# The inverse root of the second normalization moved behind the gate and up products, and all eleven chunk pairs made with seven products

**Profile.** How to read it: one execution, slowest core, us unless ns; L and a number is a source line. 1 busy time by engine, 2 the same in 40 slices (tenths; PEclk the granted TensorE clock), 3 DMA queues, 4 the chain that set the end, 5 groups by cost and what they waited for, 6 DMA issues and landing times.

```text
span 1258.3 us, 20883 instructions
## 1 busy us (share of the span) xinstructions
PE 1225.0 (97%) x8798; PEld 1215.2 (97%) x8798; DVE 748.6 (59%) x909; ACT 430.8 (34%) x599; POOL 655.3 (52%) x391
## 2 busy tenths in 40 slices
PE   7999999999999999998999999999999999999997
PEld 7999999999999999998999999999999999999997
DVE  6795798828645533349943232436443479997635
ACT  5613311425212222314433333444334443334221
POOL 2312112111222225513887787878887799898631
PEclk9999999999999999998999999999999999999998
DMA  9269522154153451113322152313222263214003
GB/s 328 90 148 173 112 87 73 52 124 161 55 182 123 149 174 50 43 43 98 141 70 77 60 171 69 95 44 101 85 86 70 92 250 137 103 53 152 34 27 112
DMA packets 141030, 135.03 MB, mean 107 GB/s; under 512 B 10480, under 2 KB 121200, under 8 KB 140944
## 3 DMA queue, kind: packets, MB, share of 16 engines
q1 hardware_dynamic: 139792, 133.74, 34.9%
q10 hardware_dynamic: 1152, 0.06, 0.1%
HBM read 97.94 MB, written 32.57 MB: 104 GB/s over the span
## 4 chain that ended last, share of the span: by engine, by line
PE 78%; DVE 13%; issue 4%; DMA 1%; ACT 1%; POOL 1%; SPq 0%; DVEq 0%; ACTq 0%; POOLq 0%
PE psum L724 32%; PE psum L954 30%; PE psum L1006 8%; PE psum L1034 4%; DVE acc L1613 2%; DVE S L1613 2%; DVE low_b L1613 1%; DVE low_a L1613 1%; PE psum L744 1%; DVE sc_a L1613 1%; DVE raw_a L1613 1%; DVE sc_b L1613 1%; DMA f_raw<-f_scratch 1%; DMA xs<-in_x_turned 1%; PE psum L836 1%
## 5 line engine op out<-in xcount | busy, mean ns | idle before, releaser
L1503 POOL TENSOR_TENSOR w_lo<-stage,w_hi 128x1024 fp32r<-128x1024 f32 (+1 forms) x50 | 121.3, 2427 | 427.8 <-ACT w_hi L1094 416.6
L954 PE MATMUL psum<-op_hi,w_hi 128*128 128x264 f32 x1064 | 216.8, 285 | 0.7 <-POOL w_lo L1542 0.4
L954 PE MATMUL psum<-op_hi,w_lo 128*128 128x264 f32 x1064 | 215.1, 283 | 0.0
L954 PEld LDWEIGHTS psum<-op_hi,w_hi 128*128 128x128 f32 x1064 | 164.4, 189 | 1.2 <-issue 0.6
L954 PEld LDWEIGHTS psum<-op_hi,w_lo 128*128 128x128 f32 x1064 | 165.1, 189 | 0.0
L724 PE MATMUL psum<-x_hi,w_hi 128*128 128x352 f32 x720 | 155.0, 324 | 1.1 <-DVE UP L1613 0.6
L724 PE MATMUL psum<-x_hi,w_lo 128*128 128x352 f32 x720 | 154.3, 323 | 0.0
L724 PE MATMUL psum<-x_lo,w_hi 128*128 128x352 f32 x720 | 154.3, 323 | 0.0
L954 PE MATMUL psum<-low_a,w_hi 128*128 128x264 f32 x684 | 138.9, 285 | 0.0
L724 PEld LDWEIGHTS psum<-x_hi,w_hi 128*128 128x128 f32 x720 | 121.5, 188 | 2.1 <-issue 1.0
L724 PEld LDWEIGHTS psum<-x_lo,w_hi 128*128 128x128 f32 x720 | 121.9, 188 | 0.0
(11 more groups left out here) (372 smaller groups left out, 2613.5 us busy)
## 6 DMA issues: line engine op xcount, KB each, us to landing
stage<-in_w_in SPq DMA_DIRECT2D x22, 512.0 KB, 4.2
stage<-in_w_ffn_up SPq DMA_DIRECT2D x22, 512.0 KB, 4.8
f_scratch<-gs SPq DMA_DIRECT2D x40, 264.0 KB, 2.1
f_raw<-f_scratch SPq DMA_DIRECT2D x5, 2112.0 KB, 8.2
pair_y<-in_w_ffn_gate SPq DMA_DIRECT2D x20, 512.0 KB, 5.2
stage<-in_w_ffn_down SPq DMA_DIRECT2D x10, 512.0 KB, 4.1
pair_y<-in_w_ffn_down SPq DMA_DIRECT2D x10, 512.0 KB, 4.3
xs<-in_x_turned SPq DMA_DIRECT2D x8, 528.0 KB, 7.5
```

The source lines that it names most:

```text
L954: mm = pe.matmul(out[:, b, :], w[:, slot, k * P:(k + 1) * P], x[:, b * HB:(b + 1) * HB], start=(first and k == 0 and step == 0), stop=(k = ...
L1503: pool.tensor_tensor(to[:, slot, 0:cols], stage[:, slot, 0:cols], hi[:, slot, 0:cols], ALU.subtract).then_inc(lo_ready, 1)
```

**Starting point.**

| what | before |
|---|---|
| time, median of 3 (range) | 1264.2 us (1260.16 to 1264.38) |
| the profiled execution: its time, its span | 1260.13 us, 1258.3 us |
| TensorE matmuls: busy, number | 1225.0 us (97%), 8798 |
| VectorE, ScalarE, GpSimd busy | 748.6, 430.8, 655.3 us |
| waits of TensorE at `down_first`, all | 4.4 + 0.2 us |
| waits of TensorE at the outputs of `down_out` | 5.2 us in 9 |

**Computes.**

```python
h = h + merged @ w_out                        # 1024 -> 1024, 1056 frames
n2 = rmsnorm(h, g_ffn)                        # h * rsqrt(mean(h*h) + eps) * g_ffn
h = h + (silu(n2 @ w_gate) * (n2 @ w_up)) @ w_down    # 1024 -> 2816 -> 1024
y = rmsnorm(h, g_final)
```

**Patch.** The eleventh pair is no longer made the plain way before the others: all eleven go through `pair`, and five groups, in place of four, through `down_out`. The plain end keeps two hidden tiles in place of four. The input of the pairs is now the hidden state times its gain, without the root. Its differences, high and low parts are made tile by tile while TensorE makes the output projection that they come from (`tile(T_OUT + n, ...)`), with the last of the eight tiles' parts behind it. The sums of squares and the spreading of the roots stand between products of the first pair. VectorE multiplies each quarter of a gate result by the root (`scale_gate`, or as it takes it), and once more before the up result is multiplied in (`f_scaled`): seven more multiplications of 128x528 for each of the eleven pairs.

```diff
-S_FFN, T_FFN = 44, 56
-S_DOWN, T_DOWN = 48, 60
-T_LAST = T_DOWN + 8
+T_LAST = T_OUT + 8
 HALF = T // 2
 HB = HALF // 2
 KH = KD // 2
 PIECE = KH * P
-N_GU = FCH - 1
+N_GU = FCH
 N_PAIR = 2 * N_GU
-GROUPS = (N_GU - 2) // 2
+GROUPS = (N_GU - 1) // 2
...
-            def sum_squares(i):
-                if i not in (4, 5, 6):
-                    return
-                if i == 4:
-                    pe.wait_ge(sq_used, KD - 1)
-                    pe.matmul(aux[:, 0, 0:TT], ones[:, :], zeros[:, 0:TT], start=True, stop=False, skip_group_check=True)
-                for tt in range(3 * (i - 4), 3 * (i - 3)):
-                    mm = pe.matmul(aux[0:tok(tt), 0, tt:tt + 1], sq_sum[:, tt * P:tt * P + tok(tt)], ones[:, 0:1],
-                                   start=False, stop=False, skip_group_check=True)
-                if i == 6:
-                    mm.then_inc(ss_turned, 1)
-            def spread_rows(i):
-                if i > 2:
-                    return
-                if i == 0:
-                    pe.wait_ge(diag_ready, 2)
-                for tt in range(3 * i, 3 * (i + 1)):
-                    out = aux[:, tt // 4, (tt % 4) * P:(tt % 4 + 1) * P] if tt < 8 else bank_a[:, 2, 384:384 + DEC]
+            def sum_squares():
+                pe.wait_ge(sq_used, KD - 2)
+                pe.wait_ge(sq_ready, KD)
+                pe.matmul(psum[:, 4, 0:TT], ones[:, :], zeros[:, 0:TT], start=True, stop=False, skip_group_check=True)
+                for tt in range(TT):
+                    for src in (sq_sum[:, tt * P:tt * P + tok(tt)], sq[:, 1, tt * P:tt * P + tok(tt)]):
+                        mm = pe.matmul(psum[0:tok(tt), 4, tt:tt + 1], src, ones[:, 0:1], start=False, stop=False,
+                                       skip_group_check=True)
+                mm.then_inc(ss_turned, 1)
+            def spread_rows():
+                pe.wait_ge(diag_ready, 2)
+                pe.wait_ge(c_taken, C11)
+                for tt in range(TT):
+                    out = psum[:, 4 + tt // 4, (tt % 4) * P:(tt % 4 + 1) * P] if tt < 8 else bank_a[:, 2, 384:384 + DEC]
                     mm = pe.matmul(out, ones[0:tok(tt), :], diag2[0:tok(tt), tt, 0:tok(tt)], start=True, stop=True)
-                if i == 2:
-                    mm.then_inc(row_ready, 1)
+                mm.then_inc(row_ready, 1)
...
-            tile(T_OUT + 7, bank_b, 1, ALL, x_hi, x_lo)
-            pe.wait_ge(lo_ready, S_FFN + 1)
-            tile(T_FFN, bank_a, 0, ALL, hg_hi, hg_lo, ready=hg_lo_ready, between=sum_squares)
-            pe.wait_ge(lo_ready, S_FFN + 2)
-            tile(T_FFN + 1, bank_b, 1, ALL, hg_hi, hg_lo, between=spread_rows)
-            pe.wait_ge(lo_ready, S_FFN + 3)
-            tile(T_FFN + 2, bank_a, 0, ALL, hg_hi, hg_lo)
-            def tile_by_blocks():
-                pe.wait_ge(lo_ready, S_FFN + 4)
-                pe.wait_ge(evac_done, T_FFN + 2)
-                for b in range(3):
-                    for k in range(KD):
-                        for step, (w, x) in enumerate(((w_hi, hg_hi), (w_hi, hg_lo), (w_lo, hg_hi))):
-                            mm = pe.matmul(bank_b[:, b, 0:BLK], w[:, 1, k * P:(k + 1) * P], x[:, k, b * BLK:(b + 1) * BLK],
-                                           start=(k == 0 and step == 0), stop=(k == KD - 1 and step == 2))
-                    mm.then_inc(up_block if b < 2 else tile_done, 1)
-            tile_by_blocks()
-            def down_first(n, r):
-                if n % 4 == 0 and r == 0:
-                    pe.wait_ge(lo_ready, S_DOWN + 1 + n // 4)
-                if r == 0:
-                    pe.wait_ge(evac_done, T_DOWN + n - 1)
-                col = (4 * r + n % 4) * P
-                for step, (w, x) in enumerate(((w_hi, f_hi), (w_hi, f_lo), (w_lo, f_hi))):
-                    for b in range(3):
-                        mm = pe.matmul((bank_b if n % 2 else bank_a)[:, b, 0:BLK], w[:, n // 4, col:col + P],
-                                       x[:, r, b * BLK:(b + 1) * BLK], start=(r == 0 and step == 0),
-                                       stop=(r == 1 and step == 2))
-                if r:
-                    mm.then_inc(tile_done, 1)
...
                 if fresh:
-                    pe.wait_ge(op_hi_ready, MADE.index(j) + 1)
                     for step, (w, is_low) in enumerate(((w_hi4, 0), (w_lo4, 0), (w_hi4, 1))):
-                        if is_low:
-                            pe.wait_ge(op_lo_ready, LOWS.index(j) + 1)
                         for k in range(KH):
-                            x = op_tile(j, k)[is_low]
+                            if step == 0:
+                                pe.wait_ge(op_hi_ready, HIGH_ORDER.index((j, k)) + 1)
+                            if is_low:
+                                pe.wait_ge(op_lo_ready, LOW_ORDER.index((j, k)) + 1)
+                            x = (low_tile if is_low else high_tile)(j, k)
...
+                    if p == 0 and i == 1:
+                        sum_squares()
+                    if p == 0 and i == 4:
+                        spread_rows()
...
-            def last_down(i, f):
+            def last_down(i):
                 (c0, c), n, out = CHUNKS[i // KD], i % KD, last_bank(i)
-                wl_at = wt_low if f else pair_y_low
-                for r in range(2):
-                    col = r * 4 * P + (n % 4) * P
-                    k = 2 * f + r
-                    wh, wl = wt_hi[:, f, n // 4, col:col + P], wl_at[:, n // 4, col:col + P]
+                for k in range(2):
+                    col = k * 4 * P + (n % 4) * P
+                    wh, wl = wt_hi[:, n // 4, col:col + P], wt_low[:, n // 4, col:col + P]
                     for step, (w, x) in enumerate(((wh, t_hi), (wh, t_lo), (wl, t_hi))):
-                        mm = pe.matmul(out, w, x[:, k, c0:c0 + c],
-                                       start=(f == 0 and r == 0 and step == 0), stop=(f == 1 and r == 1 and step == 2))
-                return mm
+                        mm = pe.matmul(out, w, x[:, k, c0:c0 + c], start=(k == 0 and step == 0), stop=(k == 1 and step == 2))
+                mm.then_inc(tile_done, 1)
...
+            def out_tile(n):
+                if n < KD - 2:
+                    split(S_OUT + n + 2, n % 2, landed(S_OUT + n + 2), T_OUT + n + 1)
+                else:
+                    pair_high(0, 2 * (n - KD + 2))
+                    pair_high(0, 2 * (n - KD + 2) + 1)
+                raw_h(n)
+                squares(n)
+            for n in range(KH):
+                out_tile(n)
+                op_high(B11, n)
+                op_high(T1, n)
+            for n in range(KH, KD - 1):
+                out_tile(n)
+                op_high(B21, n - KH)
+                op_high(T2, n - KH)
+            for j in (T3, B22, T4):
+                for k in range(KH - 1):
+                    op_high(j, k)
+            out_tile(KD - 1)
+            op_high(T2, KH - 1)
+            k = KH - 1
+            gate_phase(0, (((op_high, B21, k), (op_high, T3, k)), ((op_high, B22, k), (op_high, T4, k), (root, 2)), ()))
+            up_phase(0)
...
+            pair_sums(0)
+            add_square(KD - 2)
+            pair_low(0)
+            for p in range(1, N_PAIR):
+                pair_sums(p)
...
+            def op_low(j, k):
+                dve.wait_ge(op_hi_ready, HIGH_ORDER.index((j, k)) + 1)
+                tt_(low_tile(j, k), raw_tile(j, k), high_tile(j, k), SUB).then_inc(op_lo_ready, 1)
+            def add_x(n):
                 dve.wait_ge(tile_done, T_OUT + n + 1)
                 dve.wait_ge(xt_in[n], 16)
+                h = htmp[:, n % 2, :]
+                tt_(b3(h), B3 if n % 2 else A3, b3(h), ADD).then_inc(evac_done, 1)
+            def first_sum(k):
+                dve.wait_ge(raw_ready, k + 1)
+                tt_(raw_tile(T1, k), raw_tile(T4, k), raw_tile(B11, k), SUB).then_inc(t1_ready, 1)
+            def other_sums(k):
+                dve.wait_ge(raw_ready, KH + k + 1)
+                dve.wait_ge(t1_ready, k + 1)
+                tt_(raw_tile(T2, k), raw_tile(B22, k), raw_tile(T1, k), SUB).then_inc(t2_ready, 1)
+                tt_(raw_tile(T3, k), raw_tile(B22, k), raw_tile(T4, k), SUB).then_inc(t3_ready, 1)
+                dve.wait_ge(t2_ready, k + 1)
+                dve.wait_ge(t3_ready, k + 1)
+                tt_(raw_tile(T4, k), raw_tile(B21, k), raw_tile(T2, k), SUB).then_inc(t4_ready, 1)
+            for k in range(KH):
+                add_x(k)
+                first_sum(k)
+                dve.wait_ge(t1_ready, k + 1)
+                op_low(B11, k)
+            for k in range(KH - 1):
+                add_x(KH + k)
+                other_sums(k)
+                dve.wait_ge(t4_ready, k + 1)
+                op_low(T1, k)
+                op_low(B21, k)
+                op_low(T2, k)
+            for j in (T3, B22, T4):
+                for k in range(KH - 1):
+                    op_low(j, k)
+            add_x(KD - 1)
+            other_sums(KH - 1)
```

(68 more changed lines are left out.)

429 lines of the change are left out of this document (151 added, 278 removed).

**Outcome.** The edit cost 0.62% of the run time.

The changed kernel takes 1269.44 us, median of 6 runs (1268.03 to 1272.24). The kernel before, run beside it, takes 1261.92 us (1260.16 to 1264.38). The ratio is 1.0062, with a 95% interval of 1.0046 to 1.0078: slower by some 0.6%. The profiled execution has a span of 1266.9 us against 1258.3 us, 8.6 us more.

A forecast was written before the change was run, and what follows sets the result against it. TensorE was taken to bound the kernel nearly everywhere. Gains of 10.9 us from matmuls, 4.4 from a wait and about 3 from the clock made some 18 us; 13 to 14 came back, giving 1260 us, range 1247 to 1274.

The forecast's parts named there:

- The matmul count: TensorE's products: 576 matmuls of 352 frames leave, 672 of 264 come; 87.3 us against 76.4 us, a gain of 10.9.
- the wait and the slow stretch that go: Ahead of the plain down products: a 4.4 us wait goes, and a stretch at granted clock 0.50, about 3 us.
- The wait at the new seam: First pair behind the output projection: VectorE is late, nine low parts precede the last tile's addition; TensorE waits 5 us.
- The clock and the sums: First pair: 2.5 us lost to a lower clock after the wait, 1.5 us to twice as many small sums-of-squares matmuls.
- The turn to the down products: Down stage: a fifth group adds a turn where 70 matmuls start in 10 us in place of 84, about 1.5 us.
- The plain end: Halved for TensorE but not for VectorE, busy 6.97 of 10 us there; about 3 us of that saving is lost.
- The rival: In the pairs: root multiplications and GpSimd's weight parts slow each other, about a microsecond per pair, 1275 us; slower had 0.24.

**Why the prediction was wrong.**

The forecast was a small gain, 1260 us, made of 18 us won and 13 to 14 us given back. Measured was a loss: 1269.44 us against 1261.92 us. The time lies inside the forecast's range, 1247 to 1274 us, but on the other side of the kernel before. The main cause is the first pair of gate and up products that now starts straight behind the output projection: its first call takes 41.3 us, where the first call before took 20.4 us and a later one takes 20.5 us. That is 20.9 us given back in one place, forecast at 9 us (5 of waiting, 2.5 of clock, 1.5 of small matmuls). The mechanism named there was right, the terms were mis-sized. The forecast counted only the added small matmuls, while all of them now stand in this call; without the 4.2 us that half of them and the spreading of the roots took elsewhere before, nearly 17 us stand against the 9.

- **The matmul count.** 576 matmuls of 352 frames against 672 of 264 was said to win 10.9 us, the wait and the slow stretch that go, 7. With both traces cut into stretches, the trade as such wins 25.3 us, or 21.1 us without those 4.2 us. This step was right in direction and too small.
- **The wait at the new seam** (the place where the pairs meet the stage before). The forecast had VectorE late because nine low parts stand ahead of the addition of the last output tile, and TensorE waiting 5 us. It waited 9.2 us. The nine took 10.0 us, 1.11 us each on average, the first 6 us of it beside GpSimd, and the addition, the differences and the low part came after them in a chain of another 5.4 us. With that addition and the work that hangs on it put ahead of all but one of the nine, the wait fell to 3.1 us and the ratio to the kernel before from 1.0062 to 1.001; with the low part also ahead of two differences that it doesn't need, the wait fell to 0.6 us and the ratio to 0.9974. So the order is shown to be the cause.
- **The clock and the sums.** The clock was said to fall after the wait and to cost 2.5 us, the added small matmuls 1.5 us. The clock stayed at half for some 15 us, and not for the wait alone: when the wait was filled with matmuls, it held at 1.00 up to the row of small matmuls that makes the sums of squares and fell in its course. With these spread out between large matmuls it stayed at 1.00 there. The forecast sized the sums by their number and not by their standing in one row; they took 7.5 us, at half clock, where half as many had taken 2.1 us before. The products behind them lost another 2.0 us.
- **The turn to the down products.** A fifth group was said to cost 1.5 us as one more turn of groups. The excess was 4.0 us, with one wait of 5.8 us. It lies not at the added turn but at the first one: the first output took 18.0 us in place of 10.4, the added group's four outputs 41.0 us, less than four at the old mean. There the last pair's root multiplications and a low part delay VectorE. The multiplications moved ahead alone gained nothing (ratio 1.0062, as without), since the wait moved to the load of the second group's operand; with that load ahead too the ratio was 1.0024.
- **The plain end.** 3 us of its saving were said to be lost because VectorE's work is not halved. 6.2 us were lost, but hardly that way: TensorE waited 0.6 us there. Some 54 small matmuls took 5.6 us before and are not halved either, which is 2.8 us; the large matmuls took 1.9 us more than half of their old time, at a granted clock of 0.90 in place of 0.97, and the small ones 1.4 us more than before. What holds the clock down there stays open. Behind the last plain matmul 2.8 us more were lost; scaling four of the second chunk's tiles later brought 1.9 us of that back, so VectorE's share in it is shown.
- **The rival.** The multiplications by the root and GpSimd slowing each other in every pair was the way given to a slower kernel, at 1275 us. It is not what happened: a call of `pair` takes 20.5 us before and after, and with these multiplications cut to one column the 21 later calls took 429.2 in place of 429.9 us.

All terms of loss had been named, and most came out at close to twice their size or more. What was read too low was VectorE's in-order chain at the two seams: in these traces a late start is passed on through every operation behind it until a stretch where VectorE is idle. With the order mended at both seams and in the end, and the sums spread out, the same change takes 1253.1 us, 0.8% below the kernel before (ratio 0.992, 0.9902 to 0.9937).

**What to carry to other kernels.**

When work moves under a neighbouring stage, list the in-order queue of the engine that does it and ask for each operation which consumer needs it first; here taking 87.7 us of busy time off VectorE saved 2.7 us, and putting one addition and what follows from it ahead of subtractions whose results were needed later saved 6.5 us. Price a seam by the chain behind its last operand, not by the sum of the work, and expect a mended wait to appear again at the next thing that queue meets. Keep many tiny matmuls from standing in a row between stages, and then read the granted clock to see whether spreading them helped.

**What the runs showed of the hardware that was not expected.**

In a row of one-column matmuls TensorE's granted clock fell to half, though the profile shows the engine as busy all the time: with the wait in the first call of `pair` filled with matmuls, 5.00 of 5 us busy at 545 to 550 us, the clock fell to 0.87 in that stretch and 0.50 in the next. The Trainium skill says in "TensorE: Matmul & The Clock Gate", Part 1: The HAM clock gate, that the gate is set by how busy the array has been of late. These rows agree in that the clock changed with what the array was given, and they show that a stretch which the profile has as busy throughout can still lose it. In the plain end, with two small matmuls behind each large one, the clock fell to 0.61 all the same.

Tiny operations of VectorE can last as long as a large one of GpSimd. A multiplication of the root's Newton step, 9 columns, took this in the run with spread-out sums, and ended with GpSimd's operation of 512 columns in the second line, within 0.02 us:

```profile
547.93 1.18 DVE L1579 TENSOR_TENSOR ss<-ss 128x9 f32<-128x9 f32 x1
```

```profile
547.83 1.26 POOL L1501 TENSOR_TENSOR w_lo<-stage,w_hi 128x512 fp32r<-128x512 f32 x1
```

The same operation took this in the changed kernel, where GpSimd stood idle:

```profile
553.95 0.17 DVE L1573 TENSOR_TENSOR ss<-ss 128x9 f32<-128x9 f32 x1
```

Two more of that step's operations took 1.02 and 1.15 us and also ended with one of GpSimd's; one that started between two of GpSimd's took 0.17 us. It does not hold for every operation: the step's reciprocal took 0.20 us in the midst of a GpSimd operation. The Trainium skill says in "SBUF — State Buffer", Who interferes with whom, that the port pair which the two engines share is held by one for a whole instruction and not divided. The factor of seven on 9 columns agrees with that, where a shared rate would have cost far less.
